# Chunk 0 one unit further ahead before each normalization, its scaling dealt out between chunk 1's last units

## The chip, the cores and the metric

The kernel runs on one core of a Trainium2 chip. The metric is the device time of one execution in microseconds (us). TensorE (PE) multiplies matrices, ScalarE (ACT), VectorE (DVE) and GpSimd (POOL) do the elementwise work, and SyncE (SP) issues the weight loads. The engines run in parallel, each through its own instructions in the order of the program, and meet only at semaphores.

## What is computed

One layer of a decoder for 512 prompt tokens and 32 sample tokens (T = 544) of width 1024. Three steps follow one another, each with a residual and a layer normalization over the 1024 features of a token:

```
h1 = layer_norm(ALPHA*x  + 0.5*swiglu(x,  ffn1_w1, ffn1_w3, ffn1_w2), ln1_g, ln1_b)
h2 = layer_norm(ALPHA*h1 + mixer(h1) @ w_out,                        ln2_g, ln2_b)
y  = layer_norm(ALPHA*h2 + 0.5*swiglu(h2, ffn2_w1, ffn2_w3, ffn2_w2), ln3_g, ln3_b)

def layer_norm(x, g, b):
    mu = mean(x, axis=-1); var = mean(square(x - mu), axis=-1)
    return (x - mu) * rsqrt(var + LN_EPS) * g + b
```

The mixer has a pooling branch and a sliding-window attention branch, and some of their inputs are returned as caches. The change touches neither.

## The kernel before

Features lie on the 128 partitions in 8 tiles (KD = DOWN = 8), tokens along the free axis in two chunks, c = 0 and 1, of C = 272. A **unit** is one 128-column tile of a weight matrix. For each unit and each chunk TensorE accumulates one PSUM bank in `part`: for each 128-row tile of the weights three matmuls, since weights and activations are each split into a high and a low half (high by high, high by low, low by high). A unit of an FFN's second matrix has 11 such tiles (KF), so 33 matmuls; a unit of `w_out` has 8, so 24. In what follows (o, c) is unit o of the eight, for chunk c.

The weights of a unit arrive in `raw`; `split` turns them into halves: ScalarE copies to `ring_hi` (and `ext_hi` for the tiles beyond 8), VectorE subtracts to `ring_lo` (and `ext_lo`), which raises `lo_done`, and `part` waits for that. The ring has SLOTS = 4 slots, so unit u can be split only when unit u-4 has been multiplied for both chunks. Chunk 1 is the later one, so ScalarE's part of the split of unit o+4 stands behind the evacuation of (o, 1):

```
act.wait_ge(mm_done[1], u - (SLOTS - 1))
ins = act.activation(ring_hi[:, s, 0:n, :], raw[:, r, 0:n, :], ACT.Copy)
```

Each product then goes through `residual`: ScalarE copies the bank to `tmp_a`, VectorE adds it to the residual stream `y`. Chunk 0 runs LAG = 2 units ahead of chunk 1, so the order on every engine is (0,0) (1,0) (2,0) (0,1) (3,0) (1,1) and so on to (7,0) (5,1) (6,1) (7,1).

Three times a normalization follows such a run of eight units: after FFN 1 (l = 0; the mixer's units come next), after `w_out` (l = 1; FFN 2 comes next), and after FFN 2 (l = 2; the transposes of the output come next). Its sums are gathered beside the units: VectorE takes deviations from a rough mean (`deviation`), ScalarE squares them, GpSimd adds them up (`norm_sums`). `stats` on TensorE forms the means of a chunk from these sums and the last unit. Then VectorE forms the variance and subtracts the mean (`norm_center`, five instructions), ScalarE takes the root (`norm_std`), VectorE the reciprocal (`norm_reciprocal`), and for each of the 8 tiles VectorE scales `y` and ScalarE adds the bias into `act_hi` (`norm_scale`, `norm_affine`), and VectorE, two tiles later, forms `act_lo`. For l = 2 VectorE scales in four pairs of tiles and ScalarE does the rest. The first `part` of the next stage waits for `act_lo` tile by tile, and four units of chunk 0 stand ahead of the first unit of chunk 1 there.

Before the change `stats` for chunk 0 follows (5,1), `norm_center` for chunk 0 stands ahead of the residual of (6,1), and the whole scaling of chunk 0 stands behind the residual of (7,1), followed by chunk 1's own `norm_center`, `norm_reciprocal` and `norm_scale`.

Of the kernel before, what the change touches and what calls it, by code (L numbers as in the profile page):

```python
# [29 lines left out]
KD = D // P  # L30
# [48 lines left out]

TOK_TILES = [(0, 128, 0), (128, 128, 0), (256, 16, 0), (272, 128, 1), (400, 112, 1), (512, 32, 1)]  # L80


# [33 lines left out]
def program(nc, a, out):  # L116
    ctx = ExitStack()
    with ctx:
# [160 lines left out]

        def splits(b, s, fourth=False):  # L280

            norm_follows = b + DOWN in (MIX_BASE, FFN2_BASE, UNITS)
            if s < DOWN or not norm_follows:
                return [b + s + 2] if b + s + 2 < UNITS else []
            if s == DOWN or b + DOWN == UNITS:
                return []
            return [b + DOWN + 2, b + DOWN + 3] if fourth else [b + DOWN + 2]

# [109 lines left out]
        def _(pool):  # L400
# [39 lines left out]
            def all_norm_sums(l):  # L440
                for s in range(DOWN + LAG):
                    norm_sums(l, 0, s)
                    norm_sums(l, 1, s - LAG)

# [73 lines left out]
        def _(act):  # L518
# [32 lines left out]

            def norm_affine(l, c):

                for o in range(LAST_AFFINE if (l, c) == (2, 1) else KD):
# [16 lines left out]
            def residual(u, c, n, scale):  # L571

                if n:
                    act.wait_ge(y_done[c], n)
                through(u, c, ACT.Copy, scale=scale)

            def ffn(l, base, y_n):
                for half in range(2):
# [29 lines left out]
                    for s in range(DOWN + LAG):  # L608
                        if s < DOWN:
                            residual(b + s, 0, y_n + s, 0.5)  # L610
                            if half == 1:
                                norm_beside(l, 0, s)
                        if half == 1 and s == DOWN:
                            norm_std(l, 0)
                        if s >= LAG:
                            residual(b + s - LAG, 1, y_n + s - LAG, 0.5)
                            if half == 1:
                                norm_beside(l, 1, s - LAG)
                            if half == 1 and s == DOWN + 1:
                                norm_affine(l, 0)  # L620
                            for u in splits(b, s, fourth=True):
                                split(u, unit_kind(u))
                    y_n += DOWN
# [110 lines left out]
            for s in range(MIX1 + LAG):  # L734
# [10 lines left out]
                beside(s)  # L745
            for s in range(KD + LAG):
                if s < KD:
                    residual(WO_BASE + s, 0, y_before(1) + s, 1.0)
                    norm_beside(1, 0, s)
                if s == KD:  # L750
                    norm_std(1, 0)
                if s >= LAG:
                    residual(WO_BASE + s - LAG, 1, y_before(1) + s - LAG, 1.0)
                    norm_beside(1, 1, s - LAG)
                    if s == KD + 1:
                        norm_affine(1, 0)
                    for u in splits(WO_BASE, s, fourth=True):
                        split(u, unit_kind(u))
            ffn(2, FFN2_BASE, 3 * DOWN)
# [13 lines left out]
        def _(dve):  # L773
# [81 lines left out]

            def norm_scale(l, c):

                dve.wait_ge(center_done[c], l + 1)
                dve.wait_ge(rec_done[c], l + 1)
                if l == 2:  # L860
                    r = stat[:, c:c + 1, :].broadcast_to([P, 2, C])
                    for i in range(KD // 2):
# [3 lines left out]
                for o in range(KD + 2):  # L866
                    if o < KD:
# [20 lines left out]
            def ffn(l, base, hid_n):  # L888
                for half in range(2):
# [25 lines left out]
                    b += UP  # L915
                    for s in range(DOWN + LAG):
                        if l == 2 and half == 0 and s in (0, LAG):
                            dve.wait_ge(biased[s // LAG], 2 * KD)
                        if s < DOWN:
                            residual(b + s, 0, s, 1.0 if half else ALPHA)  # L920
                            if half == 1:
                                deviation(l, 0, s)
                        if half == 1 and s == DOWN:
                            norm_center(l, 0)
                        if s >= LAG:
                            residual(b + s - LAG, 1, s - LAG, 1.0 if half else ALPHA)
                            if half == 1:
                                deviation(l, 1, s - LAG)
                            if half == 1 and s == DOWN:
                                norm_reciprocal(l, 0)  # L930
                            if half == 1 and s == DOWN + 1:
                                norm_scale(l, 0)
                            for u in splits(b, s):
                                split(u, unit_kind(u))

# [156 lines left out]
            for s in range(MIX1 + LAG):  # L1092
# [11 lines left out]
                beside(s)  # L1104
            for s in range(KD + LAG):
                if s in (0, LAG):
                    dve.wait_ge(biased[s // LAG], KD)
                if s < KD:
                    residual(WO_BASE + s, 0, s, ALPHA)
                    deviation(1, 0, s)  # L1110
                if s == KD:
                    norm_center(1, 0)
                if s >= LAG:
                    residual(WO_BASE + s - LAG, 1, s - LAG, ALPHA)
                    deviation(1, 1, s - LAG)
                    if s == KD:
                        norm_reciprocal(1, 0)
                    if s == KD + 1:
                        norm_scale(1, 0)
                    for u in splits(WO_BASE, s):  # L1120
                        split(u, unit_kind(u))
            ffn(2, FFN2_BASE, 2 * KF)
# [14 lines left out]
        def _(pe):  # L1137
# [48 lines left out]
            def ffn(l, base, act_l, hid_n):  # L1186
                for half in range(2):
# [38 lines left out]

                    for s in range(DOWN + LAG):
                        if l == 0 and half == 0 and s == 1:
                            pe.wait_ge(vecs_done, 1)
                        if s < DOWN:  # L1230
                            part(b + s, 0, KF, hid_hi, hid_lo, ready=hid_wait(0) if s == 0 else None)
                        if half == 1 and s == 2:
                            shift(l, 0)
                        if s >= LAG:
                            part(b + s - LAG, 1, KF, hid_hi, hid_lo, ready=hid_wait(1) if s == LAG else None)
                        if half == 1 and s == 2 + LAG:
                            shift(l, 1)
                        if half == 1 and s == DOWN - 1:
                            stats(l, 0)
# [157 lines left out]
            for s in range(MIX1 + LAG):  # L1397
# [6 lines left out]
                beside(s)  # L1404
            for s in range(KD + LAG):
                def m_wait(c):
                    return lambda k: pe.wait_ge(m_done[c], k + 1)
                if s < KD:
                    part(WO_BASE + s, 0, KD, m_hi, m_lo, ready=m_wait(0) if s == 0 else None)
                if s == 2:  # L1410
                    shift(1, 0)
                if s >= LAG:
                    part(WO_BASE + s - LAG, 1, KD, m_hi, m_lo, ready=m_wait(1) if s == LAG else None)
                if s == 2 + LAG:
                    shift(1, 1)
                if s == KD - 1:
                    stats(1, 0)
# [69 lines left out]
```

## Time and profile before

| | us |
|---|---|
| median of the runs | 1168.05 |
| fastest run | 1167.87 |
| span of the profiled execution | 1165.2 |
| median less that span | 2.85 |

The profiled execution is given by its span, from its first instruction to its last; what an execution's time has beside the span is the 2.85 us of the last line. A third run took 4292.71 us and isn't used. All times in the profile are us from the start of the span. In the views below a line is that of `before`; the timeline merges neighbouring instructions of one kind into a row (x4), whose duration is then that of all of them, and the idle time in brackets is the engine's own, with what ended it.

### The profile page before, as it was taken

Reading aid. Unit: us, or ns where it says so; the run is one execution under the profiler, and the core shown is the slowest. Engines: PE = TensorE matmul, PEld = TensorE weight load, DVE = VectorE, ACT = ScalarE, POOL = GpSimd, SP = SyncE. Lnnn points to the kernel's source line nnn. Section 1 sums busy time; section 2 is a strip of 40 time slices with the busy share of each in tenths; the row PEclk is TensorE's granted clock in tenths of the full one; section 3 lists DMA queues with packets and bytes.
Section 4 is the critical chain, followed back from the end, with each engine's and each line's share of the span. In section 5 each row is a group of like instructions: output and inputs, shape, how many; then the busy total and the mean of one; then the engine's idle time right before and its main releaser. Section 6 shows DMA issues by size and latency. Waiting matters only on the chain.

```text
span 1165.2 us, 21801 instructions
## 1 busy us (share of the span) xinstructions
PE 1136.7 (98%) x8774; PEld 1110.7 (95%) x8774; DVE 556.8 (48%) x957; ACT 376.4 (32%) x676; POOL 149.6 (13%) x171
## 2 busy tenths in 40 slices
PE   6999999999999999999999999799999999999996
PEld 6999999999999989998899999699999999999994
DVE  3343433243443486877455555943443324444347
ACT  5222222122133334374442243422222222223334
POOL 2000000000002468400000015500000000000240
PEclk9999999999999989999999999999999999999998
DMA  9233441233333243221132332133243213234102
GB/s 250 73 91 90 124 134 56 73 91 91 95 107 88 70 120 74 76 64 37 46 91 73 96 105 78 50 91 89 78 119 94 73 56 109 79 90 132 43 1 77
DMA packets 191416, 101.16 MB, mean 87 GB/s; under 512 B 15129, under 2 KB 189453, under 8 KB 191320
## 3 DMA queue, kind: packets, MB, share of 16 engines
q1 hardware_dynamic: 189136, 95.77, 28.8%
q0 software_dynamic: 2208, 4.38, 1.2%
q8 instruction: 52, 0.85, 0.3%
q14 instruction: 20, 0.16, 0.0%
HBM read 97.63 MB, written 3.68 MB: 87 GB/s over the span
## 4 chain that ended last, share of the span: by engine, by line
PE 91%; DVE 6%; ACT 2%; issue 1%; DMA 0%; SPq 0%; DVEq 0%; ACTq 0%
PE psum L1157 29%; PE psum L1159 29%; PE psum L1158 28%; DVE y L868 1%; DVE act_lo L875 1%; PE psum L1341 1%; DVE y L849 1%; DVE ring_lo L788 1%; DVE stat L854 1%; PE psum L1357 1%; ACT ring_hi L528 0%; DMA xin<-in_x_prompt 0%; PE psum L1373 0%; DVE y L813 0%; PE psum L1269 0%
## 5 line engine op out<-in xcount | busy, mean ns | idle before, releaser
L1157 PE MATMUL psum<-act_hi,ring_hi 128*128 128x272 f32 x1824 | 532.0, 292 | 8.8 <-DVE act_lo L875 4.9
L1159 PE MATMUL psum<-act_hi,ring_lo 128*128 128x272 f32 x1824 | 530.3, 291 | 0.0
L1158 PE MATMUL psum<-act_lo,ring_hi 128*128 128x272 f32 x1824 | 527.0, 289 | 0.0
L1157 PEld LDWEIGHTS psum<-act_hi,ring_hi 128*128 128x128 f32 x1824 | 345.6, 189 | 17.7 <-DVE act_lo L875 9.3
L788 DVE TENSOR_TENSOR ring_lo<-raw,ring_hi 128x1024 fp32r<-128x1024 f32 (+1 forms) x170 | 202.0, 1189 | 305.7 <-ACT ring_hi L528 258.8
L1158 PEld LDWEIGHTS psum<-act_lo,ring_hi 128*128 128x128 f32 x1824 | 346.3, 190 | 0.0
L1159 PEld LDWEIGHTS psum<-act_hi,ring_lo 128*128 128x128 f32 x1824 | 345.4, 189 | 0.0
L528 ACT ACTIVATE ring_hi<-raw 128x1024 fp32r<-128x1024 f32 (+1 forms) x170 | 172.4, 1016 | 234.7 <-PE psum L1159 232.6
L568 ACT ACTIVATE tmp_a<-psum 128x272 f32<-128x272 f32 x184 | 73.2, 398 | 424.4 <-PE psum L1159 363.6
L1157 PE MATMUL psum<-hid_hi,ring_hi 128*128 128x272 f32 x512 | 148.6, 290 | 0.0
L1158 PE MATMUL psum<-hid_lo,ring_hi 128*128 128x272 f32 x512 | 147.0, 287 | 0.0
L1159 PE MATMUL psum<-hid_hi,ring_lo 128*128 128x272 f32 x512 | 146.9, 287 | 0.0
L813 DVE SCALAR_TENSOR_TENSOR y<-y,tmp_a 128x272 f32<-128x272 f32 x80 | 37.2, 465 | 160.5 <-ACT tmp_a L568 160.5
L432 POOL TENSOR_TENSOR fsum<-y 128x272 f32<-128x272 f32 x6 | 4.6, 773 | 734.4 <-DVE y L813 734.4
L1158 PEld LDWEIGHTS psum<-hid_lo,ring_hi 128*128 128x128 f32 x512 | 96.4, 188 | 0.2
L1157 PEld LDWEIGHTS psum<-hid_hi,ring_hi 128*128 128x128 f32 x512 | 96.2, 188 | 0.3
L1159 PEld LDWEIGHTS psum<-hid_hi,ring_lo 128*128 128x128 f32 x512 | 96.4, 188 | 0.0
L800 DVE TENSOR_TENSOR tmp_v<-psum,tmp_a 128x272 f32<-128x272 f32 x88 | 38.7, 440 | 78.1 <-PE psum L1159 77.8
L1158 PE MATMUL psum<-hid_lo,ext_hi 128*128 128x272 f32 x192 | 55.4, 288 | 0.0
L1157 PE MATMUL psum<-hid_hi,ext_hi 128*128 128x272 f32 x192 | 55.2, 288 | 0.0
L1159 PE MATMUL psum<-hid_hi,ext_lo 128*128 128x272 f32 x192 | 55.2, 288 | 0.0
L432 POOL TENSOR_TENSOR fsum<-fsum,y 128x272 f32<-128x272 f32 x30 | 32.0, 1066 | 92.4 <-DVE y L813 92.4
(185 smaller groups left out, 1184.6 us busy)
## 6 DMA issues: line engine op xcount, KB each, us to landing
raw<-in_ffn_w SPq DMA_DIRECT2D x176, 256.0 KB, 3.2
raw<-in_ffn_w SPq DMA_DIRECT2D x32, 512.0 KB, 4.0
raw<-in_w_in SPq DMA_DIRECT2D x52, 256.0 KB, 3.3
ext_raw<-in_ffn_w SPq DMA_DIRECT2D x32, 192.0 KB, 4.1
raw<-in_w_out SPq DMA_DIRECT2D x16, 256.0 KB, 3.2
raw<-in_w_pool_out SPq DMA_DIRECT2D x16, 128.0 KB, 2.3
raw<-in_w_attn_out SPq DMA_DIRECT2D x16, 128.0 KB, 2.7
xin<-in_x_prompt SPq DMA_DIRECT2D x3, 512.0 KB, 5.7
```

The costliest lines, as they stand in the source:

```text
L432: pool.tensor_tensor(fsum[:, c, :], first, y[:, o, tok(c)], ALU.add).then_inc(fsum_done[c], 1)
L528: ins = act.activation(ring_hi[:, s, 0:n, :], raw[:, r, 0:n, :], ACT.Copy)
L568: act.activation(tmp_a[:, c, :], psum[:, bank_of(u if at is None else at, c), 0:C], func, scale=scale) \
L788: ins = dve.tensor_tensor(ring_lo[:, s, 0:n, :], raw[:, r, 0:n, :], ring_hi[:, s, 0:n, :], ALU.subtract)
L800: dve.tensor_tensor(tmp_v[:, c, :], psum[:, bank_of(at, c), 0:C], tmp_a[:, c, :], ALU.mult) \
L813: dve.scalar_tensor_tensor(out=y[:, o, tok(c)], in0=y[:, o, tok(c)], scalar=factor, in1=tmp_a[:, c, :], op0=ALU.mult, op1=ALU.add).then_in ...
L849: ins = dve.tensor_tensor(half, half, mean, ALU.subtract)
L854: dve.reciprocal(stat[:, c, :], stat[:, c, :]).then_inc(rec_done[c], 1)
L868: dve.scalar_tensor_tensor(out=y[:, o, tok(c)], in0=y[:, o, tok(c)], scalar=ln_gb[:, 2 * l, o:o + 1], in1=stat[:, c, :], op0=ALU.mult, op1 ...
L1157: pe.matmul(o, weights(s, k, True), x_hi[:, k, tok(c)], start=k == 0, stop=False)
L1158: pe.matmul(o, weights(s, k, True), x_lo[:, k, tok(c)], start=False, stop=False)
L1159: ins = pe.matmul(o, weights(s, k, False), x_hi[:, k, tok(c)], start=False, stop=k == kn - 1)
```

## The change

One table, `LAST_STEPS`, now gives all engines the order of the eight units ahead of a normalization: (7,0) is moved ahead of (4,1), so that chunk 0 ends with two units in a row and chunk 1 with four. `stats` for chunk 0 moves from behind (5,1) to behind (4,1), and `norm_center` and `norm_std` from ahead of (6,1)'s residual to behind (4,1)'s. The scaling of chunk 0 is cut in three by `AFFINE_AFTER`: tiles 0 to 3 behind the residual of (5,1), tiles 4 and 5 behind (6,1), tiles 6 and 7 behind (7,1). The split of unit 10, counted from the first of the eight (it is the third unit of the next stage), now stands ahead of the last piece of the scaling instead of behind the whole. Which splits are made, and behind which unit of chunk 1, stays the same. No instruction is added or taken away.

```
+DOWN_STEPS = [(0, 0), (1, 0)] + [(o - c * LAG, c) for o in range(LAG, DOWN) for c in range(2)] + [(6, 1), (7, 1)]
+AFFINE_AFTER = {5: (0, 4), 6: (4, 6), 7: (6, KD)}
+LAST_STEPS = DOWN_STEPS[:10] + [(6, 0), (7, 0), (4, 1), (5, 1), (6, 1), (7, 1)]
...
+        def freed_split(b, o, last, fourth=False):
+            if o + SLOTS < DOWN or not last:
+                return [b + o + SLOTS] if b + o + SLOTS < UNITS else []
+            if o == DOWN - 2 or b + DOWN == UNITS:
                 return []
+            return [b + o + SLOTS - (o == DOWN - 1), b + DOWN + 3][:1 + (fourth and o == DOWN - 1)]
...
+                    for o, c in LAST_STEPS if half else DOWN_STEPS:
+                        if l == 2 and half == 0 and o == 0:
+                            dve.wait_ge(biased[c], 2 * KD)
+                        residual(b + o, c, o, 1.0 if half else ALPHA)
+                        if half == 1:
+                            deviation(l, c, o)
+                            if (o, c) == (5, 1):
+                                norm_reciprocal(l, 0)
+                        if c:
+                            for u in freed_split(b, o, half):
+                                split(u, unit_kind(u))
+                        if half == 1 and (o, c) == (4, 1):
                             norm_center(l, 0)
-                        if s >= LAG:
-                            residual(b + s - LAG, 1, s - LAG, 1.0 if half else ALPHA)
-                            if half == 1:
-                                deviation(l, 1, s - LAG)
-                            if half == 1 and s == DOWN:
-                                norm_reciprocal(l, 0)
-                            if half == 1 and s == DOWN + 1:
-                                norm_scale(l, 0)
-                            for u in splits(b, s):
-                                split(u, unit_kind(u))
+                        if half == 1 and c and o in AFFINE_AFTER:
+                            norm_scale(l, 0, *AFFINE_AFTER[o])
...
+                    for o, c in LAST_STEPS if half else DOWN_STEPS:
...
+                        part(b + o, c, KF, hid_hi, hid_lo, ready=hid_wait(c) if o == 0 else None)
...
+                        if half == 1 and (o, c) == (4, 1):
                             stats(l, 0)
```

The loops of ScalarE and GpSimd, and those over the units of `w_out`, are rewritten in the same way.

**ScalarE, the end of FFN 1 (l = 0).** In these rows `tmp_a<-psum` is the evacuation of a unit (`mm_done0` or `mm_done1` tells the chunk), `p<-p` a square, and `ring_hi`, `ext_hi` a split; the first row is (3,1). Before:

```order
L568 ACTIVATE tmp_a<-psum 128x272 [waits evac1,mm_done1,y_done1]
L545 ACTIVATE p<-p 128x816 [waits dev_done1]
L545 ACTIVATE p<-p 128x272 [waits dev_done1]
L528 ACTIVATE ring_hi<-raw 128x1024 [waits mm_done1,raw_in3]
L530 ACTIVATE ext_hi<-ext_raw 128x384
L568 ACTIVATE tmp_a<-psum 128x272 [waits evac0,mm_done0,y_done0]
L545 ACTIVATE p<-p 128x272 [waits dev_done0]
L568 ACTIVATE tmp_a<-psum 128x272 [waits evac1,mm_done1,y_done1]
```

The same place of the changed kernel:

```order
L571 ACTIVATE tmp_a<-psum 128x272 [waits evac1,mm_done1,y_done1]
L548 ACTIVATE p<-p 128x816 [waits dev_done1]
L548 ACTIVATE p<-p 128x272 [waits dev_done1]
L531 ACTIVATE ring_hi<-raw 128x1024 [waits mm_done1,raw_in3]
L533 ACTIVATE ext_hi<-ext_raw 128x384
L571 ACTIVATE tmp_a<-psum 128x272 [waits evac0,mm_done0,y_done0]
L548 ACTIVATE p<-p 128x272 [waits dev_done0]
L571 ACTIVATE tmp_a<-psum 128x272 [waits evac0,mm_done0,y_done0]
L548 ACTIVATE p<-p 128x272 [waits dev_done0]
L571 ACTIVATE tmp_a<-psum 128x272 [waits evac1,mm_done1,y_done1]
```

The split of unit 7 stays behind (3,1); behind it now stand (6,0) and (7,0), where (6,0) and (4,1) stood.

**VectorE, the last units and chunk 0's scaling (l = 0).** Here `y<-y,tmp_a` is a residual, `p<-y,stat` a deviation, `y<-y,vecs,stat` the scaling of a tile, `act_lo` its low half, `ring_lo` a split, and `stat<-psum,stat` the first step of `norm_center`. Before, from the reciprocal on:

```order
L854 RECIPROCAL stat<-stat 128x272 [waits std_done0]
L813 SCALAR_TENSOR_TENSOR y<-y,tmp_a 128x272 [waits evac1]
L834 TENSOR_TENSOR p<-y,stat 128x272 [waits sqsum_done1,y_done1]
L868 SCALAR_TENSOR_TENSOR y<-y,vecs,stat 128x272 [waits rec_done0,center_done0]
L868 SCALAR_TENSOR_TENSOR y<-y,vecs,stat 128x272 x2
L875 SCALAR_TENSOR_TENSOR act_lo<-y,vecs,act_hi 128x272 [waits aff_done0]
```

The changed kernel, from the reciprocal to the residual of (7,1):

```order
L850 RECIPROCAL stat<-stat 128x272 [waits std_done0]
L784 TENSOR_TENSOR ring_lo<-raw,ring_hi 128x1024 [waits hi_done]
L865 SCALAR_TENSOR_TENSOR y<-y,vecs,stat 128x272 [waits rec_done0,center_done0]
L865 SCALAR_TENSOR_TENSOR y<-y,vecs,stat 128x272 x2
L872 SCALAR_TENSOR_TENSOR act_lo<-y,vecs,act_hi 128x272 [waits aff_done0]
L865 SCALAR_TENSOR_TENSOR y<-y,vecs,stat 128x272
L872 SCALAR_TENSOR_TENSOR act_lo<-y,vecs,act_hi 128x272 [waits aff_done0]
L809 SCALAR_TENSOR_TENSOR y<-y,tmp_a 128x272 [waits evac1]
L830 TENSOR_TENSOR p<-y,stat 128x272 [waits sqsum_done1,y_done1]
L865 SCALAR_TENSOR_TENSOR y<-y,vecs,stat 128x272
L872 SCALAR_TENSOR_TENSOR act_lo<-y,vecs,act_hi 128x272 [waits aff_done0]
```

Four tiles are scaled ahead of the residual of (6,1), whose evacuation on ScalarE stands behind the four bias steps.

**VectorE, the end of chunk 0's scaling (l = 0).** Before, the last rows ahead of chunk 1's `norm_center`:

```order
L875 SCALAR_TENSOR_TENSOR act_lo<-y,vecs,act_hi 128x272 [waits aff_done0]
L868 SCALAR_TENSOR_TENSOR y<-y,vecs,stat 128x272
L875 SCALAR_TENSOR_TENSOR act_lo<-y,vecs,act_hi 128x272 [waits aff_done0] x3
L788 TENSOR_TENSOR ring_lo<-raw,ring_hi 128x1024 [waits hi_done]
L843 TENSOR_TENSOR stat<-psum,stat 128x272 [waits stats_done1]
```

The same of the changed kernel, from the residual of (7,1):

```order
L809 SCALAR_TENSOR_TENSOR y<-y,tmp_a 128x272 [waits evac1]
L830 TENSOR_TENSOR p<-y,stat 128x272 [waits sqsum_done1,y_done1]
L784 TENSOR_TENSOR ring_lo<-raw,ring_hi 128x1024 [waits hi_done]
L865 SCALAR_TENSOR_TENSOR y<-y,vecs,stat 128x272
L872 SCALAR_TENSOR_TENSOR act_lo<-y,vecs,act_hi 128x272 [waits aff_done0]
L865 SCALAR_TENSOR_TENSOR y<-y,vecs,stat 128x272
L872 SCALAR_TENSOR_TENSOR act_lo<-y,vecs,act_hi 128x272 [waits aff_done0] x3
L839 TENSOR_TENSOR stat<-psum,stat 128x272 [waits stats_done1]
```

The split now stands directly behind the deviation of (7,1), and only two tiles are left to scale behind it.

## Rows read from the trace of the kernel before

**Rows 1.** The page: busy time, share of the span and instructions of each engine

```profile
PE 1136.7 (98%) x8774; PEld 1110.7 (95%) x8774; DVE 556.8 (48%) x957; ACT 376.4 (32%) x676; POOL 149.6 (13%) x171
```

**Rows 2.** Chain that ended last, in order of time: start, duration, what

```profile
443.52 0.39 PE psum L1157
...
755.89 0.59 PE psum L1157
```

**Rows 3.** Timeline, TensorE: start, duration, instruction; each row is a unit's first matmul

```profile
392.30 0.29 PE L1157 MATMUL psum<-hid_hi,ring_hi 128*128 128x272 f32 x1
...
396.44 0.29 PE L1157 MATMUL psum<-hid_hi,ring_hi 128*128 128x272 f32 x1
...
712.01 0.29 PE L1157 MATMUL psum<-m_hi,ring_hi 128*128 128x272 f32 x1
...
1121.20 0.29 PE L1157 MATMUL psum<-hid_hi,ring_hi 128*128 128x272 f32 x1
```

**Rows 4.** Timeline, TensorE: statistics of chunk 1; [idle before <- what ended it]

```profile
731.52 1.25 PE L1177 MATMUL psum<-fsum,mean_w 128*128 128x272 f32 x2 [2.40 <-POOL fsum L432]
...
1145.77 0.72 PE L1183 MATMUL psum<-p,mean_w 128*128 128x272 f32 x2 [0.21 <-ACT p L545]
```

**Rows 5.** Timeline, VectorE, end of FFN 1 (l = 0)

```profile
398.29 1.13 DVE L790 TENSOR_TENSOR ext_lo<-ext_raw,ext_hi 128x384 fp32r<-128x384 f32 x1
...
401.23 0.68 DVE L813 SCALAR_TENSOR_TENSOR y<-y,tmp_a 128x272 f32<-128x272 f32 x1 [0.98 <-ACT tmp_a L568]
...
403.83 1.23 DVE L788 TENSOR_TENSOR ring_lo<-raw,ring_hi 128x1024 fp32r<-128x1024 f32 x1 [1.45 <-ACT ring_hi L528]
405.36 0.44 DVE L813 SCALAR_TENSOR_TENSOR y<-y,tmp_a 128x272 f32<-128x272 f32 x1 [0.30 <-ACT tmp_a L568]
405.84 0.44 DVE L834 TENSOR_TENSOR p<-y,stat 128x272 f32<-128x272 f32 x1
409.47 0.44 DVE L813 SCALAR_TENSOR_TENSOR y<-y,tmp_a 128x272 f32<-128x272 f32 x1 [3.19 <-ACT tmp_a L568]
...
411.83 1.23 DVE L788 TENSOR_TENSOR ring_lo<-raw,ring_hi 128x1024 fp32r<-128x1024 f32 x1 [1.45 <-ACT ring_hi L528]
...
419.57 0.44 DVE L813 SCALAR_TENSOR_TENSOR y<-y,tmp_a 128x272 f32<-128x272 f32 x1 [0.22 <-ACT tmp_a L568]
...
429.96 0.43 DVE L843 TENSOR_TENSOR stat<-psum,stat 128x272 f32<-128x272 f32 x1
```

**Rows 6.** Timeline, VectorE, end of w_out (l = 1)

```profile
713.42 1.39 DVE L788 TENSOR_TENSOR ring_lo<-raw,ring_hi 128x1024 fp32r<-128x1024 f32 x1 [1.45 <-ACT ring_hi L528]
...
717.00 0.88 DVE L813 SCALAR_TENSOR_TENSOR y<-y,tmp_a 128x272 f32<-128x272 f32 x1 [0.78 <-ACT tmp_a L568]
...
719.80 1.23 DVE L788 TENSOR_TENSOR ring_lo<-raw,ring_hi 128x1024 fp32r<-128x1024 f32 x1 [1.45 <-ACT ring_hi L528]
...
722.64 0.44 DVE L813 SCALAR_TENSOR_TENSOR y<-y,tmp_a 128x272 f32<-128x272 f32 x1 [0.78 <-ACT tmp_a L568]
...
725.01 1.23 DVE L788 TENSOR_TENSOR ring_lo<-raw,ring_hi 128x1024 fp32r<-128x1024 f32 x1 [1.45 <-ACT ring_hi L528]
...
742.35 0.43 DVE L843 TENSOR_TENSOR stat<-psum,stat 128x272 f32<-128x272 f32 x1
```

**Rows 7.** Timeline, VectorE, end of FFN 2 (l = 2)

```profile
1123.04 1.13 DVE L790 TENSOR_TENSOR ext_lo<-ext_raw,ext_hi 128x384 fp32r<-128x384 f32 x1
...
1145.17 2.62 DVE L864 TENSOR_TENSOR y<-y,stat 128x544 f32<-128x544 f32 x4
1147.71 0.44 DVE L843 TENSOR_TENSOR stat<-psum,stat 128x272 f32<-128x272 f32 x1
```

**Rows 8.** Windows: length, PE, PEld, DVE, ACT, POOL busy, PEclk (granted clock), DMA, GB/s

```profile
424.00:426.00 2.00, 1.94 (x6) 1.42 (x6) 2.00 (x4) 0.84 (x2) 1.97 (x3) 0.51 0.91 255
428.00:430.00 2.00, 2.00 (x11) 2.00 (x10) 2.00 (x4) 1.40 (x3) 2.00 (x3) 0.50 0.19 68
733.00:735.00 2.00, 2.00 (x6) 1.35 (x4) 2.00 (x6) 1.68 (x4) 0.00 (x0) 0.58 0.02 4
```

More of the change, by code:

```diff
@@ L550, in norm_std, with norm_affine @@
                     .then_inc(std_done[c], 1)
-            def norm_affine(l, c):
-                for o in range(LAST_AFFINE if (l, c) == (2, 1) else KD):
+            def norm_affine(l, c, first=0, last=KD):
+                for o in range(first, min(last, LAST_AFFINE) if (l, c) == (2, 1) else last):
                     bias = ln_gb[:, 2 * l + 1, o:o + 1]
@@ L745, in _ @@
                 beside(s)
[L746 to L750, printed above, removed]
-                    norm_std(1, 0)
[L752 to L758, printed above, removed]
+            for o, c in LAST_STEPS:
+                residual(WO_BASE + o, c, y_before(1) + o, 1.0)
+                norm_beside(1, c, o)
+                if c:
+                    for u in freed_split(WO_BASE, o, True, fourth=True):
+                        split(u, unit_kind(u))
+                if (o, c) == (4, 1):
+                    norm_std(1, 0)
+                if c and o in AFFINE_AFTER:
+                    norm_affine(1, 0, *AFFINE_AFTER[o])
             ffn(2, FFN2_BASE, 3 * DOWN)
@@ L854, in norm_reciprocal, with norm_scale @@
                 dve.reciprocal(stat[:, c, :], stat[:, c, :]).then_inc(rec_done[c], 1)
-            def norm_scale(l, c):
-                dve.wait_ge(center_done[c], l + 1)
-                dve.wait_ge(rec_done[c], l + 1)
+            def norm_scale(l, c, first=0, last=KD):
+                if first == 0:
+                    dve.wait_ge(center_done[c], l + 1)
+                    dve.wait_ge(rec_done[c], l + 1)
                 if l == 2:
                     r = stat[:, c:c + 1, :].broadcast_to([P, 2, C])
-                    for i in range(KD // 2):
+                    for i in range(first // 2, last // 2):
                         pair = y[:, 2 * i:2 * i + 2, tok(c)]
@@ L865, in norm_scale @@
                     return
-                for o in range(KD + 2):
+                for o in range(first, last if last < KD else KD + 2):
                     if o < KD:
@@ L1104, in _ @@
                 beside(s)
[L1105 to L1111, printed above, removed]
-                    norm_center(1, 0)
[L1113 to L1121, printed above, removed]
+            for o, c in LAST_STEPS:
+                if o == 0:
+                    dve.wait_ge(biased[c], KD)
+                residual(WO_BASE + o, c, o, ALPHA)
+                deviation(1, c, o)
+                if (o, c) == (5, 1):
+                    norm_reciprocal(1, 0)
+                if c:
+                    for u in freed_split(WO_BASE, o, True):
+                        split(u, unit_kind(u))
+                if (o, c) == (4, 1):
+                    norm_center(1, 0)
+                if c and o in AFFINE_AFTER:
+                    norm_scale(1, 0, *AFFINE_AFTER[o])
             ffn(2, FFN2_BASE, 2 * KF)
@@ L1225, in hid_wait @@
                         return lambda k: pe.wait_ge(hid_done[c], hid_n + k + 1)
-                    for s in range(DOWN + LAG):
-                        if l == 0 and half == 0 and s == 1:
+                    for o, c in LAST_STEPS if half else DOWN_STEPS:
+                        if l == 0 and half == 0 and (o, c) == (1, 0):
                             pe.wait_ge(vecs_done, 1)
[L1230 to L1238, printed above, removed]
+                        part(b + o, c, KF, hid_hi, hid_lo, ready=hid_wait(c) if o == 0 else None)
+                        if half == 1 and o == 2:
+                            shift(l, c)
+                        if half == 1 and (o, c) == (4, 1):
                             stats(l, 0)
@@ L1404, in _, with m_wait @@
                 beside(s)
[L1405 to L1416, printed above, removed]
+            def m_wait(c):
+                return lambda k: pe.wait_ge(m_done[c], k + 1)
+            for o, c in LAST_STEPS:
+                part(WO_BASE + o, c, KD, m_hi, m_lo, ready=m_wait(c) if o == 0 else None)
+                if o == 2:
+                    shift(1, c)
+                if (o, c) == (4, 1):
                     stats(1, 0)
```

41 lines of the change are left out of this document (10 added, 31 removed).

## The prediction, made before the changed kernel ran

> **What bounds the kernel now.** The page comes first: TensorE is busy for 1136.7 of 1165.2 us [rows 1], so a change that adds no matmul can win or lose only where TensorE waits. Then the chain that ended last, read in order of time: it runs through TensorE nearly throughout, except around the three normalizations, where it goes over to VectorE and comes back only when the activations of chunk 1 arrive, at 443.52 and at 755.89 us [rows 2]. Both times are those of a late tile in the first unit of chunk 1 of the next stage. So behind the first two normalizations it is not chunk 0's scaling that sets the end, but the whole row of VectorE's work up to chunk 1's last `act_lo`. VectorE's timeline shows that row: from the residual of (4,1) at 401.23 to chunk 1's `norm_center` at 429.96 [rows 5], and from 717.00 to 742.35 [rows 6]; from there chunk 1's own normalization follows, which the change leaves alone. At the third normalization VectorE leads up to the transposes of the output, and chunk 1's `norm_center` starts there at 1147.71 [rows 7].
>
> **The change, first part: (7,0) loses its cover.** A unit of the FFN takes 396.44 - 392.30 = 4.14 us, one of `w_out` 24/33 of that, 3.01 us [rows 3]. The split of unit 7 needs the slot of unit 3, so it starts only after (3,1) and its residual, deviations and squares. Until (3,1) everything runs as before, so the trace of before tells when that split lands: at 398.29 + 1.13 = 399.42, at 713.42 + 1.39 = 714.81 and at 1123.04 + 1.13 = 1124.17 [rows 5 to 7]. Before, (4,1) stood between (6,0) and (7,0) and hid this. Now TensorE comes to (7,0) directly after (6,0), at 396.44, 712.01 and 1121.20 [rows 3]. It must wait 2.98, 2.80 and 2.97 us. The order of the changed kernel shows that nothing has been done to bring that split forward, and with four slots nothing could be: when (7,0) starts, units 4 to 7 hold all four. Behind the waiting matmul stand (4,1) and everything after it; nobody else can use the time, since ScalarE and VectorE have finished (6,0) and wait for products too.
>
> **Second part: VectorE's row.** The instructions are the same, so I add up the work and put the idle times in anew. At l = 0, from 401.23 to 429.96 there are 28.73 us. Idle in it are 1.45, 0.30, 3.19, 1.45 and 0.22, together 6.61; the residual and deviation of (7,0), 405.36 to 406.28, or 0.92, now come earlier [rows 5]. That leaves 28.73 - 6.61 - 0.92 = 21.2 us of work. New idle times: the split of unit 8 waits for ScalarE's square and copy as before, 1.45. Residual (6,1) and (7,1) each wait for an evacuation that stands behind the bias steps on ScalarE; the trace has no such place, the nearest rows of a residual that waits for ScalarE are 0.22 and 0.78 [rows 5, 6], and I take 0.6, near the upper, since a bias step must end first. The split of unit 10, until now behind the whole scaling and free of waiting, comes directly behind the deviation of (7,1), so it waits for square and copy as the splits of units 8 and 9 do: 1.45. Sum 4.1, between 1.9 (0.22 twice, the last wait gone) and 4.5 (0.78 twice). The split of unit 9 loses its wait, covered by the reciprocal; statistics and mean subtraction find their inputs ready, since the statistics stand directly behind (4,1) and VectorE reaches them only after a split. With the stall, (4,1) ends at 399.42 + 2 x 4.14 = 407.70, and its residual follows as it did before, 0.65 us after the unit's end (401.23 against 396.44 + 4.14), at 408.35. Then 408.35 + 21.2 + 4.1 = 433.65: **3.7 us later** than 429.96. VectorE's idle time of 3.19 us, which the moved scaling was free to fill, is spent on the stall ahead of it.
>
> At l = 1 the same sum: 742.35 - 717.00 = 25.35; idle 1.45, 0.78 and 1.45, or 3.68; less 0.92 leaves 20.75. (4,1) ends at 714.81 + 2 x 3.01 = 720.83, its residual starts at 721.48, and 721.48 + 20.75 + 4.1 = 746.33: **4.0 us later** than 742.35 [rows 6].
>
> At l = 2 no splits follow and VectorE has time. Of the four scaling pairs that stood between (7,1)'s deviation and chunk 1's `norm_center`, 2.62 us, one is left, 0.66. Then the statistics are the later, ready at 1145.77 + 0.72 = 1146.49, instead of the start at 1147.71 [rows 4, 7]: a gain of 1.2 us, from which the stall of 2.97 is taken: **1.8 us later**.
>
> Together 3.7 + 4.0 + 1.8 = 9.5 us. GpSimd follows the same table and has no sum for unit 7, SyncE's loads wait for `lo_done` of units whose splits don't move up to the stall: nothing for either. The wait of TensorE for chunk 0's first `act_lo` disappears, but at l = 0 and 1 TensorE then waits for chunk 1 instead.
>
> **Third part: the clock.** After a wait of 2.40 us TensorE's statistics at 731.52 ran slow, and the granted clock of 733 to 735 was 0.58, near the lower of its two levels, 1.2 GHz [rows 4, 8]; that lasted some 3.5 us, to 735. After several short waits at the start of the mixer it was 0.51 and 0.50 in stretches between 424 and 430, some 6 us [rows 8]. A stall of 2.8 to 3.0 us is nearest to the wait of 2.40. Half speed for 3.5 us costs 1.75 us, and VectorE waits for the products at that time, so it counts in full. One row is thin, and whether each stall falls so is open: I take two of three, 3.5 us; the ends are 0 and three times 3.0, or 9.0.
>
> [...]
>
> **Sum.** 9.5 + 3.5 = 13.0 us on the span of 1165.2, or 1178.2; with the 2.85 us by which the median of the runs stands above that span, 1168.05 + 13.0 = **1181.0 us**, 1.1% more.
>
> **The rivals.** *Not slower: the stall is hidden*, because the split of unit 7 lands before (6,0) ends. It would have to come 2.8 us earlier than in the trace; this decides. For it speaks only that ScalarE and VectorE might do it faster with less beside them, against it that all that stands ahead of it is unchanged. Then (4,1) ends at 396.44 + 8.28 = 404.72, chunk 1's `norm_center` starts at 405.37 + 25.3 = 430.67, 0.7 later than before; at l = 1 at 718.03 + 0.65 + 20.75 + 4.1 = 743.53, 1.2 later; at l = 2 it is 1.2 earlier. Sum 0.7: 1168.8 us; with half of the new idle time (2.05 less, twice) 1164.7 us. *Much slower: TensorE stays at half clock for long*, as from 424 to 430, after each stall (9.0 us instead of 3.5) and again at the starts of the mixer and of FFN 2, where it waits for chunk 1's statistics; before, VectorE's row hid that, and it counts from the point where chunk 1's `act_lo` is there before TensorE. With 1.5 us at each of the two, 9.5 + 9.0 + 3.0 = 21.5: 1189.6 us. It passes 2% (23.4 us) if both last as long as the stretch from 424 to 430, at 3.0 each: 9.5 + 9.0 + 6.0 = 24.5.
>
> **How the numbers follow.** The forecast, stalls with a clock loss between none and that of all three, 0.80; the hidden stall 0.08; the long half clock 0.12, a third of it over 2%. Two per cent is about what a measurement of this kernel can tell from no change. The low end is the forecast without clock loss and with the lower bound of the idle time: 9.5 - 2 x 2.2 = 5.1, or 1173.2; the high end is the second rival, 1189.6. Faster by over 2% is reached by no case, 0.01; slower by over 2%: 0.05; within 2%: 0.94.
>
> **What would show it.** In the profile of the changed kernel: TensorE waits three times for `ring_lo` or `ext_lo`, 2.8 to 3.0 us each, near 396, 715 and 1130; the granted clock falls right behind; VectorE waits some 1.45 us for `ring_hi` behind the deviation of (7,1); chunk 1's `norm_center` starts about 3.7 us later than before at l = 0, and by as much more as the clock took. The first unit of the mixer no longer waits for its first tiles of `act_lo`, and starts later all the same, since chunk 1's evacuations queue behind bias steps. The prediction is wrong if these stalls aren't there, or if TensorE's stall is followed by a VectorE that catches up: idle times well under 4.1 us.

## The result, and the profile after

The changed kernel takes 1180.91 us, the median of four runs (1180.37 to 1181.37), against 1167.87 for the kernel before, the median of three (1166.43 to 1168.05) without the run of 4292.71 us, which the 1168.05 given before still counts. The ratio of the means is 1.0115, 95% interval 1.0100 to 1.0130; by the medians the kernel is 13.0 us or 1.1% slower.

The span of its profiled execution is 1179.2 us against 1165.2, which is 14.0 more. What its time has beside the span is 1.84 us. The 2.85 us taken for the kernel before is a median less the span of one execution; in the 69 executions of that kernel beside the experiments below, the time less its own span is 1.75 to 2.20 us, and the spans are 1163.4 to 1167.1 us. So about 1 of the 14.0 us probably says only that the execution profiled before was a quick one; its own time isn't on record.

The page of the changed kernel: busy time, share and instructions of each engine; it answers to [rows 1].

```profile
PE 1137.9 (96%) x8774; PEld 1113.4 (94%) x8774; DVE 556.7 (47%) x957; ACT 376.2 (32%) x676; POOL 149.4 (13%) x171
```

The same instructions, almost the same busy time, and a longer span: 12.8 of the 14.0 us are time in which TensorE is not busy. For whom it waits stands in the view of waits (engine, line, waited for: us in total, times, longest):

```profile
PE psum L1167 <- POOL fsum L436: 7.1, 2, 5.2
PE psum L1147 <- DVE ring_lo L784: 6.0, 2, 3.3
PE psum L1147 <- DVE ext_lo L786: 5.7, 2, 2.9
```

`part` (L1147) now waits for splits. Before, the view has one such line, a wait near the start of the program, which is still there:

```profile
PE psum L1157 <- DVE ring_lo L788: 3.3, 1, 3.3
```

The other wait for `ring_lo` and the two for `ext_lo` are new. TensorE's timeline gives the places, each the first matmul of (7,0):

```profile
400.08 0.39 PE L1147 MATMUL psum<-hid_hi,ring_hi 128*128 128x272 f32 x1 [2.85 <-DVE ext_lo L786]
...
720.09 0.39 PE L1147 MATMUL psum<-m_hi,ring_hi 128*128 128x272 f32 x1 [2.66 <-DVE ring_lo L784]
...
1132.56 0.60 PE L1147 MATMUL psum<-hid_hi,ring_hi 128*128 128x272 f32 x1 [2.85 <-DVE ext_lo L786]
```

Windows of TensorE behind the stalls (window: length, PE busy, PEclk as the granted clock, DMA share, GB/s) show what the clock did:

```profile
400.00:402.00 2.00, 1.92 (x13) 0.88 0.28 73
402.00:404.00 2.00, 2.00 (x11) 0.50 0.64 190
404.00:406.00 2.00, 2.00 (x15) 0.76 0.00 0
720.00:722.00 2.00, 1.91 (x15) 1.00 0.28 79
722.00:724.00 2.00, 2.00 (x18) 1.00 0.62 183
1132.00:1134.00 2.00, 1.44 (x6) 0.50 0.00 0
1134.00:1136.00 2.00, 2.00 (x13) 0.65 0.00 0
```

After the first and the third stall TensorE comes down to 1.2 GHz for a while (granted clock 0.50), after the second it stays at 2.4. Behind the first the fall comes late: the first window still has 0.88.

VectorE's timeline at the end of FFN 1, the stretch of [rows 5], shows where its row has its idle time now:

```profile
398.92 1.11 DVE L786 TENSOR_TENSOR ext_lo<-ext_raw,ext_hi 128x384 fp32r<-128x384 f32 x1
...
406.51 0.44 DVE L809 SCALAR_TENSOR_TENSOR y<-y,tmp_a 128x272 f32<-128x272 f32 x1 [5.66 <-ACT tmp_a L571]
...
410.62 0.44 DVE L809 SCALAR_TENSOR_TENSOR y<-y,tmp_a 128x272 f32<-128x272 f32 x1 [3.19 <-ACT tmp_a L571]
...
412.98 1.23 DVE L784 TENSOR_TENSOR ring_lo<-raw,ring_hi 128x1024 fp32r<-128x1024 f32 x1 [1.45 <-ACT ring_hi L531]
...
424.50 0.44 DVE L809 SCALAR_TENSOR_TENSOR y<-y,tmp_a 128x272 f32<-128x272 f32 x1 [0.46 <-ACT tmp_a L571]
...
428.54 0.44 DVE L809 SCALAR_TENSOR_TENSOR y<-y,tmp_a 128x272 f32<-128x272 f32 x1 [0.46 <-ACT tmp_a L571]
...
430.90 1.22 DVE L784 TENSOR_TENSOR ring_lo<-raw,ring_hi 128x1024 fp32r<-128x1024 f32 x1 [1.44 <-ACT ring_hi L531]
...
435.23 0.43 DVE L839 TENSOR_TENSOR stat<-psum,stat 128x272 f32<-128x272 f32 x1
```

The first row is the last part of the split of unit 7. The residuals are those of (7,0), (4,1), (6,1) and (7,1). From (4,1) at 410.62 to chunk 1's `norm_center` at 435.23 there are four idle times: 1.45, 0.46, 0.46, 1.44. The same places at l = 1 and l = 2: the last part of the split of unit 7 at 718.67 and 1131.40, the residual of (7,0) at l = 1 and that of (7,1) at l = 2, chunk 1's `norm_center` at 751.39 and 1160.60:

```profile
718.67 1.37 DVE L784 TENSOR_TENSOR ring_lo<-raw,ring_hi 128x1024 fp32r<-128x1024 f32 x1 [1.44 <-ACT ring_hi L531]
...
723.89 0.44 DVE L809 SCALAR_TENSOR_TENSOR y<-y,tmp_a 128x272 f32<-128x272 f32 x1 [2.46 <-ACT tmp_a L571]
...
751.39 0.43 DVE L839 TENSOR_TENSOR stat<-psum,stat 128x272 f32<-128x272 f32 x1
...
1131.40 1.11 DVE L786 TENSOR_TENSOR ext_lo<-ext_raw,ext_hi 128x384 fp32r<-128x384 f32 x1
...
1158.40 0.44 DVE L809 SCALAR_TENSOR_TENSOR y<-y,tmp_a 128x272 f32<-128x272 f32 x1 [1.47 <-ACT tmp_a L571]
...
1160.60 0.44 DVE L839 TENSOR_TENSOR stat<-psum,stat 128x272 f32<-128x272 f32 x1 [0.65 <-PE psum L1173]
```

From these starts and those of [rows 5 to 7] the 14.0 us can be added up. The split of unit 7 is the point of reference: its last part starts 0.63 us later than before at l = 0, 5.25 at l = 1 (718.67 against 713.42), 8.36 at l = 2 (1131.40 against 1123.04). In each normalization the delay grows from there to `norm_center`; between them and at the end it changes little:

| stretch | us |
|---|---|
| up to the split at l = 0 | 0.63 |
| l = 0: 435.23 - 429.96 - 0.63 | 4.64 |
| from there to the split at l = 1: 5.25 - 5.27 | -0.02 |
| l = 1: 751.39 - 742.35 - 5.25 | 3.79 |
| from there to the split at l = 2: 8.36 - 9.04 | -0.68 |
| l = 2: 1160.60 - 1147.71 - 8.36 | 4.53 |
| chunk 1's last normalization and the output: 14.0 - 12.89 | 1.11 |

### The profile page after: what moved, and what is told of

The parts are those of the page before. It is cut to its first block, busy times and chain, and to the rows that moved or that the text cites. A ratio compares the mean times of both kernels' runs of the same rounds, so it can differ in the third digit from the quotient of the medians.

```text
span 1179.2 us, 21801 instructions
## 1 busy us (share of the span) xinstructions
PE 1137.9 (96%) x8774; PEld 1113.4 (94%) x8774; DVE 556.7 (47%) x957; ACT 376.2 (32%) x676; POOL 149.4 (13%) x171
## 4 chain that ended last, share of the span: by engine, by line
PE 89%; DVE 7%; ACT 2%; issue 1%; DMA 0%; SPq 0%; DVEq 0%; ACTq 0%
PE psum L1147 28%; PE psum L1149 28%; PE psum L1148 28%; DVE y L865 1%; DVE y L845 1%; DVE act_lo L872 1%; DVE ring_lo L784 1%; DVE stat L850 1%; PE psum L1326 1%; ACT ring_hi L531 1%; PE psum L1342 1%; DMA xin<-in_x_prompt 0%; PE psum L1254 0%; DVE p L830 0%; DVE y L809 0%
## 5 line engine op out<-in xcount | busy, mean ns | idle before, releaser
L1147 PE MATMUL psum<-act_hi,ring_hi 128*128 128x272 f32 x1824 | 531.0, 291 | 5.5 <-DVE ring_lo L784 3.3
L1147 PEld LDWEIGHTS psum<-act_hi,ring_hi 128*128 128x128 f32 x1824 | 345.2, 189 | 11.4 <-DVE act_lo L872 4.1
L1147 PE MATMUL psum<-hid_hi,ring_hi 128*128 128x272 f32 x512 | 150.0, 293 | 5.7 <-DVE ext_lo L786 5.7
L1147 PEld LDWEIGHTS psum<-hid_hi,ring_hi 128*128 128x128 f32 x512 | 97.4, 190 | 6.4 <-DVE ext_lo L786 6.1
L1147 PE MATMUL psum<-hid_hi,ext_hi 128*128 128x272 f32 x192 | 55.4, 288 | 0.0
```

Of the source, the lines that this page charges most:

```text
L1147: pe.matmul(o, weights(s, k, True), x_hi[:, k, tok(c)], start=k == 0, stop=False)
```

## The experiments

All ratios are to the kernel before, run on the same chip beside the experiments. Its median was 1167.32 us beside the first four, 1166.68 beside the next three and 1167.87 beside the last two.

| experiment | median us | ratio (95% interval) |
|---|---|---|
| e1_order_alone | 1180.22 | 1.0110 (1.0095 to 1.0126) |
| e2_deal_alone | 1169.28 | 1.0021 (1.0011 to 1.0030) |
| e3_split7_first | 1169.53 | 1.0019 (1.0010 to 1.0028) |
| e4_splits_first | 1167.51 | 1.0003 (0.9994 to 1.0012) |
| e5_old_order_splits_first | 1165.57 | 0.9990 (0.9981 to 0.9999) |
| e6_split10_last | 1164.74 | 0.9979 (0.9970 to 0.9988) |
| e7_scale_from_6 | 1162.34 | 0.9965 (0.9951 to 0.9979) |
| e8_scale_whole | 1167.52 | 0.9998 (0.9989 to 1.0007) |
| e9_old_order_scale_from_6 | 1167.22 | 1.0000 (0.9991 to 1.0010) |

My theory: the time goes to the stall of (7,0) and what follows from it, VectorE's later row and TensorE's clock. The rival: dealing out the scaling puts ScalarE and VectorE in each other's way. To compare kernels I also take from each trace the time from chunk 0's mean subtraction on TensorE (the first `shift` matmul) to chunk 1's `norm_center`, for l = 0, 1 and 2. It is 67.45, 55.35 and 60.43 us before and 72.07, 59.13 and 64.97 after.

**The two parts apart.** e1 takes the new order of the units and leaves statistics and scaling where they were; the same edits stand in the loops of every engine:

```
-AFFINE_AFTER = {5: (0, 4), 6: (4, 6), 7: (6, KD)}
+AFFINE_AFTER = {7: (0, KD)}
...
-                        if half == 1 and (o, c) == (4, 1):
+                        if half == 1 and (o, c) == (5, 1):
                             stats(l, 0)
```

> Only the order of the units is changed: (7,0) directly behind (6,0), four units of chunk 1 at the end. The statistics of chunk 0, its mean subtraction and its whole scaling stay where they were before. Stall theory (the split of unit 7 comes too late for (7,0); the dealt-out scaling costs next to nothing): TensorE waits 2.7 to 3.0 us for ring_lo or ext_lo three times, as in the changed kernel, and the time is about as long as the changed kernel's: 1178 to 1184 us. Rival (the cut scaling costs the time, through ScalarE's bias steps ahead of the evacuations and the split of unit 10; VectorE would take up the stall): 1168 to 1171 us.

It measured 1.0110, as much as the whole change within the intervals: the order alone is enough for the loss. The three stretches are 72.13, 59.36 and 65.08 us, each within 0.3 of those of the whole change, and TensorE has the same three waits, for `ring_lo` and `ext_lo`. The clock behind them:

```profile
400.00:402.00 2.00, 2.00 (x11) 0.50 0.75 223
720.00:722.00 2.00, 2.00 (x12) 0.57 0.74 220
...
1134.00:1136.00 2.00, 2.00 (x11) 0.50 0.00 0
```

Here the second stall is followed by the low level too, so the two traces aren't alike at l = 1. VectorE's timeline of e1 there, the split of unit 7, the residual of (7,0) and chunk 1's `norm_center`:

```profile
717.85 1.37 DVE L784 TENSOR_TENSOR ring_lo<-raw,ring_hi 128x1024 fp32r<-128x1024 f32 x1 [1.44 <-ACT ring_hi L531]
...
724.59 0.44 DVE L809 SCALAR_TENSOR_TENSOR y<-y,tmp_a 128x272 f32<-128x272 f32 x1 [3.98 <-ACT tmp_a L571]
...
750.80 0.43 DVE L839 TENSOR_TENSOR stat<-psum,stat 128x272 f32<-128x272 f32 x1
```

The residual comes 6.74 us after the start of the split, in the changed kernel 5.22 (718.67 to 723.89). From there to `norm_center` e1 takes 26.21 us and the changed kernel 27.50. So e1's extra clock loss hides that, by these two traces, dealing out the scaling, with the statistics one unit earlier, costs 1.3 us at l = 1. At l = 0 (28.74 without it, 28.72 with it) and l = 2 (21.72 and 21.88) it costs next to nothing.

e2 is the other half: the old order, with the scaling dealt out as far as that order allows.

```
-LAST_STEPS = DOWN_STEPS[:10] + [(6, 0), (7, 0), (4, 1), (5, 1), (6, 1), (7, 1)]
+LAST_STEPS = DOWN_STEPS
-AFFINE_AFTER = {5: (0, 4), 6: (4, 6), 7: (6, KD)}
+AFFINE_AFTER = {6: (0, 4), 7: (4, KD)}
```

> Only the scaling is dealt out, the units keep the order of before: tiles 0 to 3 behind the residual of (6,1), tiles 4 to 7 behind (7,1). Stall theory: no wait of TensorE at (7,0), VectorE's row as long as before within 1 us, a gain of up to 1 us at the output: 1166 to 1169 us. Rival (the cut scaling costs the time): 1174 to 1181 us.

It measured 1.0021, at 1169.28 us just above the range of 1166 to 1169, with stretches of 67.42, 55.85 and 61.12: dealing out costs 0.5 to 0.7 us at two of the three places, and the gain at the output isn't there. So the rival explains less than a fifth of the loss.

**The stall taken away.** e3 is the changed kernel with only the split of unit 7 moved: on ScalarE and VectorE it stands directly behind the residual of (3,1) instead of behind the squares and deviations too.

```
                         residual(b + o, c, o, 1.0 if half else ALPHA)
+                        early = half == 1 and c == 1 and o in (3,)
+                        if early:
+                            for u in freed_split(b, o, half):
+                                split(u, unit_kind(u))
                         if half == 1:
                             deviation(l, c, o)
...
-                        if c:
+                        if c and not early:
```

> The changed kernel, but the split of unit 7 is put ahead of ScalarE's squares and VectorE's deviations of (3,1), so that it lands about 2.5 us earlier. Stall theory: the wait of TensorE at (7,0) falls from 2.7 to 3.0 us to under 0.8 us, the half clock behind it goes too, and the time falls to 1167 to 1171 us. Rival (the cut scaling costs the time): 1178 to 1181 us, whatever the wait does.

It measured 1169.53, 11.4 us less than the changed kernel. The stretches shrink to 67.44, 56.85 and 60.61, by 4.63, 2.28 and 4.36 us, together 11.3: that is the same time. VectorE's timeline, and below it TensorE's windows where (7,0) runs:

```profile
392.55 0.44 DVE L817 SCALAR_TENSOR_TENSOR y<-y,tmp_a 128x272 f32<-128x272 f32 x1 [3.20 <-ACT tmp_a L571]
393.91 1.23 DVE L792 TENSOR_TENSOR ring_lo<-raw,ring_hi 128x1024 fp32r<-128x1024 f32 x1 [0.92 <-ACT ext_hi L533]
395.05 0.55 DVE L794 TENSOR_TENSOR ext_lo<-ext_raw,ext_hi 128x384 fp32r<-128x384 f32 x1
```

```profile
396.00:398.00 2.00, 2.00 (x18) 1.00 0.51 151
398.00:400.00 2.00, 2.00 (x18) 1.00 0.37 111
400.00:402.00 2.00, 2.00 (x19) 1.00 0.00 0
```

The split lands at 395.60 instead of 400.03, TensorE no longer waits at any of the three units, and the clock stays at 2.4 GHz (1.00 in the windows around (7,0) at l = 1 and 2 too). So stall and clock loss go together, and together they are most of the 13 us; no run takes the two apart.

e4 does the same on ScalarE for the splits of units 8 and 9:

```
-                        early = half == 1 and c == 1 and o in (3,)
+                        early = half == 1 and c == 1 and o in (3, 4, 5)
```

> As the kernel with the split of unit 7 first, and ScalarE also makes the splits of units 8 and 9 ahead of the squares of (4,1) and (5,1), so that VectorE doesn't wait 1.45 us for ring_hi behind the deviation of (4,1). Stall theory with VectorE's row as what sets the end of the first two normalizations: 1.2 us less at each of the two than with the split of unit 7 alone, 1165 to 1169 us. If VectorE's row does not set the end: no difference between the two.

It measured 1.0003, 2.0 us less than e3, and the stretches at l = 0 and 1 are 0.85 and 0.86 shorter. So most of the wait of 1.45 for ScalarE's copy can be had back, less than the 1.2 expected: at l = 0 the wait is gone, but the split that had it takes 1.68 us instead of 1.23.

**What the lead is worth without the stall.** e5 is the control: the order and scaling of the kernel before, with the splits of units 7 to 9 ahead of the squares on ScalarE alone.

```
+                        early = half == 1 and c == 1 and o in (3, 4, 5)
+                        if early:
+                            for u in freed_split(b, o, half, fourth=True):
+                                split(u, unit_kind(u))
```

> The order and the scaling of before; only ScalarE makes the splits of units 7, 8 and 9 ahead of the squares of (3,1), (4,1) and (5,1). If VectorE's row sets the end of the first two normalizations, its waits of 1.45 us for ring_hi count there one for one where no other idle time follows: 1.2 us less at the end of FFN 1, 2.5 us less at the end of w_out, so 1163 to 1165.5 us. Rival (TensorE's own waits for the sums set the end; the squares now come later): 1167 to 1169 us.

It measured 1165.57, just outside the range of 1163 to 1165.5: at l = 1 the stretch falls from 55.35 to 53.55, at l = 0, where 1.2 us had been expected, it stays (67.45 and 67.46). Its trace is that of its slowest execution, 1168.73 us. So without the stall to remove, earlier splits are worth 1.8 us at one place and nothing at the other.

e6 is e4 with the split of unit 10 behind the whole scaling again, on both engines:

```
-                        if c and not early:
-                            for u in freed_split(b, o, half, fourth=True):
-                                split(u, unit_kind(u))
...
                             norm_affine(l, 0, *AFFINE_AFTER[o])
+                        if c and not early:
+                            for u in freed_split(b, o, half, fourth=True):
+                                split(u, unit_kind(u))
```

> As the kernel with the splits of units 7 to 9 first, and the split of unit 10 stands behind the whole scaling again, on both engines. If VectorE's row sets the end, its wait of 1.44 us behind the deviation of (7,1) goes, at each of the first two normalizations: 1164.5 to 1166 us. If TensorE's wait for the sums sets the end: no change from 1167.5 us.

It measured 0.9979. Its stretches at l = 0 and 1 are 1.53 and 0.97 shorter than e4's: the idle 1.44 us behind (7,1) was worth about that, a little less at l = 1.

e7 is e6 with the scaling begun one unit later, e8 with none dealt out, e9 the scaling of e7 in the old order (with the splits of e5):

```
-AFFINE_AFTER = {5: (0, 4), 6: (4, 6), 7: (6, KD)}
+AFFINE_AFTER = {6: (0, 4), 7: (4, KD)}
```

> As the kernel with the split of unit 10 last, but no tile is scaled ahead of the residual of (6,1): tiles 0 to 3 behind (6,1), 4 to 7 behind (7,1). The evacuation of (6,1) then no longer stands behind four bias steps. If VectorE's row sets the end, 0.5 us less at each of the first two and up to 1 us less at the output than with the split of unit 10 last: 1163 to 1165.5 us. If the early scaling is what hides VectorE's work, 1 to 3 us more instead.

```
-AFFINE_AFTER = {5: (0, 4), 6: (4, 6), 7: (6, KD)}
+AFFINE_AFTER = {7: (0, KD)}
```

> As the kernel that scales from (6,1) on, but nothing is dealt out: the whole scaling of chunk 0 stands behind the residual of (7,1), as before the change; order of the units, early statistics and early splits stay. If VectorE's row sets the end, where the scaling stands in that row doesn't matter for the first two normalizations; at the output chunk 1's normalization starts about 2 us later: 1163 to 1165.5 us. If the dealing out itself earns the time, back to 1166 us or more.

```
-LAST_STEPS = DOWN_STEPS[:10] + [(6, 0), (7, 0), (4, 1), (5, 1), (6, 1), (7, 1)]
+LAST_STEPS = DOWN_STEPS
```

> As the kernel that scales from (6,1) on, but with the order of the units and the place of the statistics of before the change. If it is chunk 0's further lead (mean subtraction and reciprocal a unit earlier) that earns the time once the stall is gone: 1165.5 to 1168 us. If the earlier splits alone do it: 1162 to 1164 us, as with the new order.

e7 is faster than both kernels, 1162.34 us or 0.35% below the one before, and below its range of 1163 to 1165.5; its stretches are 64.70, 54.39 and 59.95, shorter than e6's by 0.36, 0.63 and 0.64. e8 misses its first range and comes to 1167.52, as its second reading had it: where the scaling stands does matter. e9 shows that it matters only with the lead: 1167.22, by the ratios (1.0000 against 0.9990) no better than e5, which has the old order with the whole scaling in one place. VectorE's timeline at l = 0 tells why. The residual of (6,1), the reciprocal ahead of it, and `norm_center` of chunk 1 in e8:

```profile
412.12 1.85 DVE L858 RECIPROCAL stat<-stat 128x272 f32<-128x272 f32 x1
...
419.19 0.44 DVE L817 SCALAR_TENSOR_TENSOR y<-y,tmp_a 128x272 f32<-128x272 f32 x1 [3.21 <-ACT tmp_a L571]
...
429.57 0.43 DVE L847 TENSOR_TENSOR stat<-psum,stat 128x272 f32<-128x272 f32 x1
```

In e7:

```profile
415.75 2.36 DVE L873 SCALAR_TENSOR_TENSOR y<-y,vecs,stat 128x272 f32<-128x272 f32 x3
...
419.81 0.44 DVE L817 SCALAR_TENSOR_TENSOR y<-y,tmp_a 128x272 f32<-128x272 f32 x1 [0.46 <-ACT tmp_a L571]
...
426.68 0.43 DVE L847 TENSOR_TENSOR stat<-psum,stat 128x272 f32<-128x272 f32 x1
```

In e9:

```profile
409.04 0.44 DVE L817 SCALAR_TENSOR_TENSOR y<-y,tmp_a 128x272 f32<-128x272 f32 x1 [3.19 <-ACT tmp_a L571]
...
416.22 1.84 DVE L858 RECIPROCAL stat<-stat 128x272 f32<-128x272 f32 x1
```

In e8 VectorE idles 3.21 us until ScalarE has evacuated a product of TensorE; in e7 four tiles are scaled there and 0.46 is left. The difference, 2.75 us, is that of the stretches (67.45 in e8, 64.70 in e7). With 0.50 at l = 2 the stretches account for 3.3 us; by the ratios e7 and e8 lie 3.9 us apart. In e9 the same idle time comes before the reciprocal, when nothing can be scaled yet; its stretch is 66.99. At l = 1, where units are shorter, VectorE idles only 0.78 us at that place in e8, against 0.46 in e7, and the stretches are 54.42 and 54.39: little to fill, nothing gained.

## Why the prediction was right

**What bounds the kernel.** Right: TensorE's busy time hardly moved (1137.9 us against 1136.7), and the delay of chunk 1's `norm_center` reached the end almost in full. Between l = 0 and l = 1 nothing was made up, between l = 1 and l = 2 only 0.68 us.

**The stall.** Right in place, cause and size: 2.85, 2.66 and 2.85 us for 2.98, 2.80 and 2.97, and the kernel without it (e3) takes 1.0019 of the time before. As foreseen, the first unit of the mixer no longer waits for its first tiles of `act_lo`, and starts later: at 430.66 instead of 422.28. My sentence that nothing could be done with four slots held only for an earlier *slot*: behind the residual of (3,1) the slot was free, and the split stood behind squares and deviations that nobody was waiting for.

**VectorE's row.** The new idle time was 3.81 us, not 4.1: the two residuals behind bias steps wait 0.46 each where I took 0.6. At l = 0, (4,1)'s residual was due at 408.35, plus the offset of 0.63: 408.98. It came at 410.62, 1.64 later, which is the clock's part (1.75 taken). From there to `norm_center` it took 24.61 us where I had 25.3: 3.81 idle and 20.8 of work for 21.2. So without the clock the delay is 3.0 us for 3.7. At l = 1, with no clock loss behind the stall and the same four idle times (1.44, 0.46, 0.46, 1.44), it is 3.79 for 4.0.

**l = 2 was mis-sized.** I let the statistics follow 1.2 us earlier than the old `norm_center` and took 1.8 us in all. Measured are 4.53. The residual of (7,0) came at 1138.72, where 1124.17 + 4.14 + 0.65 + 8.36 = 1137.32 was due, so 1.40 of it is the clock. The rest is 3.1, or 1.3 more than the term. The step that failed here is the gain of 1.2 us, and ScalarE's timeline has the place:

```profile
1156.97 1.12 ACT L564 ACTIVATE y<-y,vecs 128x272 f32<-128x272 f32 x2 [0.78 <-DVE y L861]
1157.99 0.37 ACT L571 ACTIVATE tmp_a<-psum 128x272 f32<-128x272 f32 x1
```

The last evacuation, that of (7,1), stands behind two bias steps and starts at 1157.99, although TensorE's last matmul of that unit starts at 1156.27 and lasts 0.28: 1.4 us late. Chunk 1's last sum and statistics, and so `norm_center`, wait for it. I had counted this wait at l = 0 and 1, and not at l = 2, where I said that VectorE has time. e3 bears this out: without the stall its stretch at l = 2 should be 1.2 us shorter than before, and it is 0.18 longer, 60.61 against 60.43. In its trace too the evacuation of (7,1) stands behind two bias steps and starts 1.4 us late, at 1146.94 for matmuls that end at 1145.49, and the residual waits the same 1.47 us as at 1158.40 in the changed kernel:

```profile
1147.35 0.44 DVE L817 SCALAR_TENSOR_TENSOR y<-y,tmp_a 128x272 f32<-128x272 f32 x1 [1.47 <-ACT tmp_a L571]
```

That the bias steps are the cause, and not something else in the new order, is read from the traces; no run moves them alone.

**The clock.** Two of three stalls, as taken, with 1.6 and 1.4 us for 1.75 each. Which two was luck: in e1, with the same waits, all three were followed by the low level. Over the two traces five of the six waits were followed by it, and the wait of 2.66 us ahead of 720.09 was not. What decides it stays open. The size is right where a loss fell: e1's residual of (7,0) at l = 1, with the loss, comes 1.52 us later after the split than that of the changed kernel without it.

At the end there is a loss that I had not, the last 24 transposes of the output: 5.33 us instead of 4.29. TensorE's timeline of the kernel before, that of the changed kernel, and two windows of the latter:

```profile
1154.88 4.29 PE L1269 MATMUL psum<-ident,y 128*128 128x128 f32 x24 [4.20 <-ACT y L561]
```

```profile
1167.76 5.33 PE L1254 MATMUL psum<-ident,y 128*128 128x128 f32 x24 [4.58 <-ACT y L564]
```

```profile
1168.00:1170.00 2.00, 2.00 (x11) 0.50 0.17 27
1170.00:1172.00 2.00, 2.00 (x11) 0.50 0.00 0
```

Before, the clock was at 0.50 in one such window and at 0.77 in the next.

**The sum.** Measured by my terms: row 3.0 + 3.8 + 3.1 = 9.9 us (9.5 predicted), clock 3.0 (3.5), then 1.1 at the end and 0.6 ahead of everything, less 0.7 made up: together, but for rounding, the 14.0 us of span. The prediction's 13.0 met the 13.0 of the medians this closely because l = 2 was too low and l = 0 too high, and because the span of the execution profiled before lay about 1 us further under the median than that of the changed kernel; that is luck. The prediction also took two per cent for what a measurement of this kernel can tell from no change; the 95% interval here reaches 0.15% to either side.

**The rivals.** The hidden stall fell: the split came when the trace of before said. Where e3 makes it true, the time is 1169.53, near the rival's 1168.8. The long half clock did occur: at l = 1 TensorE waited 5.2 us for `fsum` and ran at 0.50 from 742 to 748, but chunk 1's row on VectorE hid it: `norm_center` at 751.39 starts without idle time.

## What to carry to other kernels

Before a unit is moved forward, look up when its operand becomes available and what stands ahead of that on its producers' engines. Here unit 7 needed the slot of unit 3, and every square or deviation in front of its split went into TensorE's wait. Put the work that another engine is waiting for ahead of side work; here that turned 1.1% slower into 0.2% slower (e3), and three further moves (e4, e6 and e7) into 0.35% faster. In this kernel dealing work out paid where the engine idled and the inputs were there (2.75 us at l = 0 of e7), and cost where a piece put an evacuation behind its bias steps: taking (6,1)'s from behind four of them goes with 0.36 to 0.64 us less at each place (e7 against e6).

## What the hardware showed that I had not expected

Waits of TensorE of the same length need not have the same result. The timeline of e1 has this row at the second stall:

```profile
719.27 0.39 PE L1147 MATMUL psum<-m_hi,ring_hi 128*128 128x272 f32 x1 [2.66 <-DVE ring_lo L784]
```

It is the same instruction after the same 2.66 us as at 720.09 in the changed kernel, where the granted clock stayed at 1.00; in e1 it was 0.57 and 0.58 over the next windows.
